# Pre-cast weights for the gate stages, and the down casts moved within the up projection

### What does this kernel compute?

```python
h = RMSNorm(r); q, k, v, f, u, g_attn, g_pool = split(h @ w_in + b_in)
A = attention(q, k, v, bias from cumulative log sigmoid(f), causal)
P = (trailing mean of u over 2/4/8/16 - u) @ pool_w * pool_scale
m = sigmoid(g_attn) * (A @ w_attn_o) + sigmoid(g_pool) * (P @ w_pool_o)
r = r + RMSNorm(m @ w_out)
a = causal_dwconv3(RMSNorm(r) @ w_up)          # 2 * 5632 columns
r = r + RMSNorm((gelu(a_gate) * a_val) @ w_down)
```

### Which lines change?

The gate, branch and output weights are cast once to bf16 copies in DRAM, by GpSimd's queue, in 32 steps that follow every second fill item from the first head on (1 M elements each). The gate stages then load these copies through ScalarE's queue, the first three sets and slabs through SyncE's. The 16 down casts follow every fifth unit from the 34th unit of the up projection on.

```diff
@@
     r1S = dt("r1S", [128, 3 * 16 * TW], "Internal")
     h2S = dt("h2S", [128, 3 * 8 * 4 * TN], "Internal", BF16)
     actS = dt("actS", [128, 3 * 22 * 4 * TN], "Internal", BF16)
+    wgS = dt("wgS", [16 * 128, 4096], "Internal", BF16)
+    wapS = dt("wapS", [16 * 128, 2048], "Internal", BF16)
+    woutS = dt("woutS", [16 * 128, 2048], "Internal", BF16)
     wdS = dt("wdS", [16 * 128, PART * 512], "Internal", BF16)
     c8S = dt("c8S", [8, L], "Internal")
 
@@
     put_pst = [sem("put_pst0"), sem("put_pst1")]
     got_r1p = sem("got_r1p")
     got_ur = [sem(f"got_ur{g}") for g in range(3)]
+    got_wg, got_wao = sem("got_wg"), sem("got_wao")
+    got_gsrc = [sem(f"got_gsrc{i}") for i in range(3)]
     got_wd, got_act = sem("got_wd"), [sem("got_act0"), sem("got_act1")]
     got_dsrc = [sem(f"got_dsrc{i}") for i in range(3)]
     put_act = [sem(f"put_act{g}") for g in range(3)]
@@
             n, w = NPAIR[i], SET[i]
             v = {1: 0, 5: 3, 6: 4, 2: 1, 7: 5, 4: 6, 3: 2}[which]
             sr, su, got = (dsrc[(w - SD0) % 3], dsum[(w - SD0) % 2], got_dsrc[(w - SD0) % 3]) if k_ == "D" else (
-                src[w % 3], sums[w % 2], got_src[w % 3])
+                src[w % 3], sums[w % 2], (got_gsrc if k_ == "G" else got_src)[w % 3])
             if which in (1, 2, 4):
                 wt = sr[:, {1: 0, 2: 1, 4: 3}[which] * n * 128:]
                 p.wait_ge(got, w)
@@
     UM = {m: ct for ct, m in UT.items()}
 
 
+    def issue_src(e, w):
+
+        r = UNITS[MEMBERS[w][0]][2] * 128
+        e.dma_start(out=src[w % 3][:], in_=wgS[r:r + 128, :]).then_inc(got_gsrc[w % 3], T.mark(got_gsrc[w % 3], w, 16))
+
+    def issue_slabP(e, n):
+
+        g, r = divmod(n, 32)
+        s_, w_, r0 = ("ap", wapS, r) if r < 16 else ("out", woutS, r - 16)
+        e.dma_start(out=slabP[n % 3][:], in_=w_[r0 * 128:(r0 + 1) * 128, :]).then_inc(
+            got_slabP[n % 3], T.mark(got_slabP[n % 3], (s_, g, r0), 16))
+
     def scalar_program(e):
         p = Port(e, T)
         p.wait_ge(got_cvec, 0)
@@
             turned(h, ti)
 
 
+        def load_gates(w):
+
+            if w >= SU0:
+                return
+            p.wait_ge(pe_done, ("P", w - 3, 7))
+            p.wait_ge(pe_done, ("P", w - 3, 4))
+            p.wait_ge(dve_done, ("sum", w - 3, 4))
+            issue_src(e, w)
+
+        def load_slabP(n):
+
+            if n >= 96:
+                return
+            g3, r3 = divmod(n - 3, 32)
+            p.wait_ge(pe_done, ("branch", g3 * 16 + r3, 1, 1) if r3 < 16 else ("mix", g3, r3 - 16, 1))
+            issue_slabP(e, n)
+
         def copy(i, m):
 
             p.wait_ge(pe_done, ("P", i, {1: 1, 2: 6, 3: 7}[m]))
@@
                     roots("ff norm", post[0][1])
                 if prev is not None:
                     done_21(prev)
+                if k == "G" and i >= 1:
+                    load_gates(i + 2)
+                if k == "G" and a >= 2:
+                    load_slabP(g * 32 + a + 1)
                 if i == D0 - 1:
                     load_down(D0)
                 elif i >= D0:
@@
                 done_21(i)
                 if kind(i) == "G":
                     gates(i)
+                    load_slabP(UNITS[i][1] * 32 + 17)
+                    load_slabP(UNITS[i][1] * 32 + 18)
                 else:
                     g, op = UNITS[i][1], UNITS[i][3]
                     for m in range(2):
@@
                             p.wait_ge(dve_done, ("h2", g - 1, 7))
                         e.activation(out=mix[:, oc, t * TN:(t + 1) * TN], in_=bank(5 + small_n(g, oc, t) % 3)[:, 0:TN],
                                      func=AF.Copy).then_inc(act_done, T.mark(act_done, ("mix", g, oc, t)))
+                    load_slabP(g * 32 + 19 + oc)
                     square_of(mix[:, oc, :], ("B", g), oc, "squares",
                               [(act_done, ("mix", g, oc, 0)), (act_done, ("mix", g, oc, 1))])
         roots("ff norm", 2)
@@
                 behind = MEMBERS[w - 2][-1] if d >= 2 else D0 - 1
             else:
                 s, o = src[w % 3], sums[w % 2]
-                p.wait_ge(got_src[w % 3], w)
+                p.wait_ge((got_gsrc if k == "G" else got_src)[w % 3], w)
                 behind = MEMBERS[w - 2][-1] if w >= 2 else None
             for x in which:
                 if behind is not None and d == 1:
@@
         p.wait_ge(pe_done, "c tr")
         p.wait_ge(put_c8, 0)
         cast_load(got_wv[1], 0, wv[1][:].rearrange("p k m -> p (k m)"), w_v[128:256, :])
+        def cast_gates(n):
+
+            r = slice(n // 2 * 128, (n // 2 + 1) * 128)
+            if n % 2 == 0:
+                cast_load(got_wg, n // 2, wgS[r, :], w_g[r, :])
+            else:
+                cast_load(got_wao, ("ap", n // 2), wapS[r, :], w_ap[r, :])
+                cast_load(got_wao, ("out", n // 2), woutS[r, :], w_out[r, :])
+
+        n_cast = 0
         for h in range(8):
-            for item in HEADS[h]:
+            for n_, item in enumerate(HEADS[h]):
                 after(item)
+                if n_ % 2 == 1 and n_cast < 32:
+                    cast_gates(n_cast)
+                    n_cast += 1
 
         def load_src(w, part):
 
             if w >= SD0:
                 return
             k, g, a, b = UNITS[MEMBERS[w][0]]
-            w_, r = {"G": (w_g, a), "U": (w_up, a)}[k]
+            if k != "U":
+                return
             c0, c1 = ((0, 3072), (3072, 4096))[part]
-            if w >= 3:
-                behind = MEMBERS[w - 3][-1]
-                if part == 0:
-                    p.wait_ge(pe_done, ("P", behind, 7))
-                    p.wait_ge(dve_done, ("sum", w - 3, 4))
-                else:
-                    p.wait_ge(pe_done, ("P", behind, 4))
-            else:
-                p.wait_ge(pe_done, ("F", FNUM["proj", 23, 5]))
-                p.wait_ge(put_h, 5)
+            behind = MEMBERS[w - 3][-1]
+            if part == 0:
+                p.wait_ge(pe_done, ("P", behind, 7))
+                p.wait_ge(dve_done, ("sum", w - 3, 4))
+            else:
+                p.wait_ge(pe_done, ("P", behind, 4))
             cast_load(got_src[w % 3], (w, "most") if part == 0 else w, src[w % 3][:, c0:c1],
-                      w_[r * 128:(r + 1) * 128, c0:c1])
+                      w_up[a * 128:(a + 1) * 128, c0:c1])
 
         def cast_down(n):
 
             cast_load(got_wd, n, wdS[n * 128:(n + 1) * 128, :], w_down[n * 128:(n + 1) * 128, :])
-
-        def load_slabP(n):
-            g, r = divmod(n, 32)
-            if g > 2:
-                return
-            if n >= 3:
-                g3, r3 = divmod(n - 3, 32)
-                p.wait_ge(pe_done, ("branch", g3 * 16 + r3, 1, 1) if r3 < 16 else ("mix", g3, r3 - 16, 1))
-            else:
-                p.wait_ge(pe_done, ("F", len(FORDER) - 1))
-            if r < 16:
-                cast_load(got_slabP[n % 3], ("ap", g, r), slabP[n % 3][:], w_ap[r * 128:(r + 1) * 128, :])
-            else:
-                cast_load(got_slabP[n % 3], ("out", g, r - 16), slabP[n % 3][:],
-                          w_out[(r - 16) * 128:(r - 15) * 128, :])
-
-        for i in range(3):
-            load_src(i, 0)
-            load_src(i, 1)
-        for n in range(3):
-            load_slabP(n)
 
         def merged(u):
 
@@
                     halo(i)
                 if new:
                     load_src(w + 2, 1)
-                if k == "U" and (i - U0) % 2 == 0 and 0 <= (i - U0) // 2 - 2 < 16:
-                    cast_down((i - U0) // 2 - 2)
+                late = i - U0 - 3 * EARLY
+                if k == "U" and late >= 0 and late % 5 == 0 and late // 5 < 16:
+                    cast_down(late // 5)
                 if k == "G" and a >= 2:
                     merged(i - 2)
-                    load_slabP(g * 32 + a + 1)
                 squares_beside_(i)
                 post_piece(i)
             elif step[0] == "flush":
@@
                 if k == "G":
                     merged(i - 1)
                     merged(i)
-                    load_slabP(g * 32 + 17)
-                    load_slabP(g * 32 + 18)
                 else:
                     for m in range(2):
                         sum_square("squares", ("C", g), 2 * b + m)
             else:
                 g = step[1]
                 for oc in range(16):
-                    load_slabP(g * 32 + 19 + oc)
                     sum_square("squares", ("B", g), oc)
         p.wait_ge(got_r1p, 0)
         for c in range(16):
@@
                         put_pool(it[1], it[2])
                     if it[:3] == ("proj", 23, 5):
                         first_operand(0)
+                        p.wait_ge(got_wg, 15)
+                        p.wait_ge(got_wao, ("out", 15))
+                        for w in range(3):
+                            issue_src(e, w)
                 if late and i >= late[0][0]:
                     m = late.pop(0)[1]
                     load_cq(m + 3)
@@
         for _, m in late:
             put_attention(m)
```

(3 more changed lines are left out.)

### What does the profiler show before the change?

The page is one execution under the profiler, slowest core; times in us unless marked ns, Lnnn a source line. Parts: engine busy times, 40 slices in busy tenths (PEclk is TensorE's granted clock), DMA queues, the critical chain, the costliest instruction groups (busy, mean ns, idle before and its releaser), DMA issues.

```text
span 3864.1 us, 61619 instructions; the slowest of 8 cores (3827.2 to 3864.1 us)
## 1 busy us (share of the span) xinstructions
PE 3276.0 (85%) x21614; PEld 2103.2 (54%) x21685; DVE 2367.9 (61%) x3504; ACT 1350.2 (35%) x2312; POOL 841.3 (22%) x936
## 2 busy tenths in 40 slices
PE   3589989964999798989877577999999998989894
PEld 1255555632665465656544344666666665656563
DVE  3555445533451864466177466888888875677766
ACT  2225555533223222322333233555555551211111
POOL 0010101131223632552352010110111100132324
PEclk9799999986999899999988788999999998999997
DMA  9832211105677878778679889333333315465553
GB/s 172 140 55 56 46 46 43 32 27 132 109 122 157 183 146 179 150 164 167 124 158 148 140 114 146 68 63 67 66 67 66 66 46 201 177 205 210 201 182 147
DMA packets 144878, 462.57 MB, mean 120 GB/s; under 512 B 15800, under 2 KB 57016, under 8 KB 134456
## 3 DMA queue, kind: packets, MB, share of 16 engines
q0 software_dynamic: 48800, 198.76, 32.4%
q1 hardware_dynamic: 88864, 190.66, 17.2%
q10 hardware_dynamic: 6912, 69.21, 4.9%
HBM read 574.95 MB, written 105.43 MB: 176 GB/s over the span
## 4 chain that ended last, share of the span: by engine, by line
PE 67%; DMA 11%; DVE 11%; issue 5%; POOL 3%; ACT 2%; DVEq 0%; SPq 0%; POOLq 0%; ACTq 0%
PE ps L644 43%; PE ps L454 7%; PE ps L724 5%; PE ps L676 5%; PE ps L461 3%; DMA src<-w_up 2%; DMA h2S<-h2c 2%; PE ps L587 2%; PE ps L516 1%; DMA xt<-x 1%; DMA pS<-pst 1%; DVE hT L1215 1%; DMA slabP<-w_out 1%; DVE da L1419 1%; POOL sA L1679 1%
## 5 line engine op out<-in xcount | busy, mean ns | idle before, releaser
L910 ACT ACTIVATE cp<-ps 128x344 f32<-128x344 f32 x684 | 310.3, 456 | 1176.2 <-PE ps L644 525.6
L644 PE MATMUL ps<-us,src 128*128 128x344 bf16 x2112 | 366.2, 318 | 93.1 <-ACT cp L910 92.7
L454 PE MATMUL ps<-hT,slabA 128*128 128x344 bf16 x2304 | 402.2, 318 | 18.6 <-ACT ub L812 12.6
L644 PE MATMUL ps<-ur,sums 128*128 128x344 bf16 x2112 | 358.5, 313 | 61.5 <-DVE up L1447 61.5
L644 PE MATMUL ps<-ur,src 128*128 128x344 bf16 x2112 | 363.2, 316 | 0.0
L1288 DVE TENSOR_TENSOR T<-ps,cq 128x512 f32<-128x512 f32 (+4 forms) x360 | 216.1, 604 | 227.6 <-PE ps L516 153.9
L874 ACT ACTIVATE PT<-T,negc 128x512 bf16<-128x512 f32 (+4 forms) x360 | 234.4, 654 | 290.8 <-DVE T L1288 130.4
L644 PEld LDWEIGHTS ps<-us,src 128*128 128x128 bf16 x2112 | 208.6, 100 | 209.4 <-issue 103.7
L1447 DVE TENSOR_TENSOR up<-ps,cp 128x344 f32<-128x344 f32 x396 | 202.0, 512 | 175.3 <-ACT cp L910 144.0
L454 PEld LDWEIGHTS ps<-hT,slabA 128*128 128x128 bf16 x2304 | 226.9, 100 | 139.0 <-issue 27.9
L644 PEld LDWEIGHTS ps<-ur,sums 128*128 128x128 bf16 x2112 | 208.8, 99 | 169.5 <-issue 64.1
(11 more groups left out here) (159 smaller groups left out, 5671.3 us busy)
## 6 DMA issues: line engine op xcount, KB each, us to landing
dsrc<-wdS ACTq DMA_DIRECT2D x48, 1408.0 KB, 6.4
src<-w_up POOLq DMA_DIRECT2D x55, 768.0 KB, 7.6
src<-w_g POOLq DMA_DIRECT2D x48, 768.0 KB, 9.0
slabP<-w_ap POOLq DMA_DIRECT2D x48, 512.0 KB, 7.4
slabP<-w_out POOLq DMA_DIRECT2D x48, 512.0 KB, 5.5
actS<-st SPq DMA_DIRECT2D x66, 344.0 KB, 3.2
wdS<-w_down POOLq DMA_DIRECT2D x16, 1408.0 KB, 22.9
xt<-x SPq DMA_DIRECT2D x6, 2752.0 KB, 26.9
```

The lines of the kernel that those rows point to most:

```text
L454: ins = e.matmul(bank(n % 2)[:, 0:TN], lhsT=slabA[slot_of(slab)][:, k, :], rhs=hT[:, k, t * TN:(t + 1) * TN], start=(k == 0), stop=(k == 15))
L644: ins = e.matmul(bank(bk)[:, 0:TN], lhsT=wt[:, k * 128:(k + 1) * 128], rhs=rhs, start=(k == 0 and which in (1, 5, 2)), stop=(k == n - 1), ...
L910: e.activation(out=cp[m - 1][:], in_=bank(i % 2)[:, 0:TN], func=AF.Copy).then_inc(act_done, T.mark(act_done, (f"copy {m}", i)))
```

### How long did it take before?

| what | value |
|---|---|
| time, median of 3 (lowest to highest) | 3876.53 us (3867.94 to 4165.99) |
| profiled execution: its time, its span (slowest core) | 3865.87 us, 3864.1 us |
| spans of the 8 cores; mean granted clock | 3827.2 to 3864.1 us; 0.929 to 0.934 |
| TensorE matmul, VectorE, ScalarE, GpSimd busy | 3276.0, 2367.9, 1350.2, 841.3 us |
| DMA share, 1000 to 1800 us (gate stages) | 0.78 to 0.80 |
| DMA share, 2000 to 2200 us / 2600 to 3000 us (up projection) | 0.89 to 0.94 / 0.32 |
| TensorE busy, 2000 to 2400 us / 2600 to 3000 us | 263.9 / 400.0 us |
| TensorE's waits for a w_out slab | 23.3 us, 3 times |
| down cast wdS<-w_down, issue to landing | 22.9 us (median of 16) |
| w_up set (768 KB part), w_g set (768 KB part) | 7.6 us, 9.0 us |
| gate stages of row blocks 1, 2, on the chain | 1251.8 to 1485 us, 1585.7 to 1825 us |

### Did it help?

Change in run time: +1.1%.

The changed kernel takes 1.0114 times the kernel before, 95% interval [1.0091, 1.0137]: 3,917.6 to 3,917.9 us where the kernel before takes 3,868 to 3,877 us. On a second chip the ratio was 1.0125 [1.0103, 1.0148].

What follows compares the result with a forecast made beforehand. The prediction took transfers to bound the start of the up projection, where the change acts first. Sum: 3,870 - 141 - 40 + 30 = 3,719 us, with 3,650 to 3,795 us holding it 8 times in 10.

Steps and rivals of the forecast that it cites:

- The failed step: Attention, first three heads: 33.6 MB of casts, 211 us of all engines, fill some 260 us; 25 us lost.
- The start of the up projection: First 33 units, 491 us against 270 us steady: 221 us lost, 80 us stay lost, 141 us saved.
- The gate stages: bf16 weight loads relieve slab waits and slow residual transfers in the gate stages: 40 us saved.
- The later down casts: Later up projection: casts meet engines at a share of 0.32 and TensorE without idle time; counted 0.
- The first slabs' new place: The first branch slabs now follow the branch inputs: 5 us lost.
- The strongest way to the other side: Casts starve attention for 198 us, only 170 us come back: about 3,898 us; no separate chance, within 2% had 0.09.

Runs made afterwards that it cites:

- both edits: Changed kernel with casts in pieces of 512 columns and a cast step after every fifth fill item, not every second: 3,828.1 us beside 3,868 to 3,874, 0.989.

### Why was the prediction wrong?

**Main cause.** The 32 steps of gate, branch and output casts in attention cost 179 us (first gate unit at 1,125.4 us instead of 946.3), more than the change gains elsewhere, 44 + 85 us. With those steps left out the first gate unit starts at 948.8 us, and the kernel takes 3,757 us (in another execution) beside 3,905, so the whole loss is theirs. They cost it through small transfers of SyncE's queue behind 13 KB cast packets. Its stores of attention and pooling output, in the median 1.7 to 2.1 us before, take up to 74 us, and ScalarE, with two staging tiles for each kind, stands in order behind them, 154 us in all instead of 34. Its loads of the broadcast rows, 3.5 us before, take up to 74 us too, and VectorE stands 59 us for them instead of not at all. These waits grew by 179 us together; they can overlap, so that is a check of the size and no proof. TensorE's own waits grew from 110 to 269 us. With the casts cut into short pieces the longest pooling store fell to 12 us at the same load, and attention got 61 us back; with the pieces also issued in fewer steps at a time it got 114 us back. The last 65 us are not explained in full.

**The failed step.** The prediction counted the casts at 6.3 us a megabyte, 211 us of all DMA engines in a stretch of 260, said that this fills the engines and that the pooling stores and broadcast rows bear it badly, and then put 25 us on it. Mechanism named, size missed sevenfold. Three things were wrong in the sizing:

- The rate. 6.3 us was an average over the whole kernel. From 270 to 720 us queue 0 was busy 0.75 x 450 us for 40.9 MB, 8.3 us a megabyte, so 33.6 MB are 277 us: more than the 260 that I gave them.
- The pace. Cast steps were read as following the items in time. GpSimd has no wait at most items and sends several at once. With one step for each five items instead of two, attention was still 103 us longer.
- The price. A wait of the chain isn't priced by engine share. A double-buffered store through an in-order engine is priced by how long it takes to land, times the stores in a row. The first twelve pooling stores in a row took 96 us in the changed kernel and 19 in the kernel before.

The trace of the kernel before already had a row for this price, beside the down casts at the start of the up projection. Small stores of SyncE's queue are three of the longest pieces of its chain there (start us, length us, what):

```profile
2107.51 34.08 DMA h2S<-h2c
...
2152.96 22.00 DMA h2S<-h2c
2177.17 24.16 DMA h2S<-h2c
```

With only the down casts moved away, the longest of these stores took 10.3 us instead of 34.1.

**The start of the up projection**, forecast 141 us shorter by taking the down casts out: 85 us. The direction and the cause were right (that edit alone gives 0.977 of the kernel before, and the stretch goes from 477 to 391 us on core 0). The forecast left 350 us, TensorE's 270 us for 33 units plus 80 us of residual work, and 391 us were needed: the 80 us were too few. What was read as TensorE waiting 18 us at a time for w_up was the length of that load on the chain; TensorE's own waits there are for ScalarE's and VectorE's results, at most 12.1 and 26.9 us, and it was VectorE's sums that waited for w_up, 44 us in five times. VectorE, which the prediction named only as a reason for the 80 us, is the busiest engine of the stretch, 325 us; TensorE is busy 320 us and not 270, at a granted clock of 0.93. The windows of the kernel before and of the one with the down casts alone (first busy time TensorE, third VectorE):

```profile
1931.00:2408.00 477.00, 335.44 (x2001) 206.71 (x1999) 324.91 (x424) 162.12 (x270) 110.06 (x141) 0.85 0.85 145
```

```profile
1932.00:2323.00 391.00, 319.94 (x2003) 200.90 (x2001) 324.47 (x424) 159.80 (x270) 104.18 (x126) 0.93 0.59 121
```

VectorE's 325 us bound the stretch from below and leave 66 us of it open; some of these are its waits for ScalarE's copies, 27 us, and for the operand ur, 13 us.

**The gate stages**, forecast 40 us shorter with bf16 loads on another queue: 44 us (974 to 985 us over the 8 cores before, 929 to 948 us in the changed kernel). The sum was right, and with only the down casts moved it did not come, so the loads brought it. Its parts were not quite those forecast: TensorE's waits for slabs fell from 31 to 12 us, and a wait of 17 us for pooling data at the first gate unit, which the prediction did not name, went away. **The later down casts**, forecast free: the rest of the kernel is 1,455.6 us before and after. Right. **The first slabs' new place**, forecast 5 us: TensorE waits 4.9 us for the first slab, which the 44 us already contain.

The strongest way to the other side had been named with its mechanism, casts that starve attention for 198 us, at 3,898 us. That is nearly what happened: 179 us, and 3,918 us. It had been given a small chance because its price came by analogy from the up projection, while my 25 us came from no row at all; the analogy was the better evidence. That its total came within 20 us is in part luck: it had 19 us too many lost in attention and 41 us too many coming back, and the two errors partly cancel.

### What carries over to other kernels?

Moving bulk transfers out of a crowded stretch into a quiet one is priced by the shortest-buffered small transfer that lives in the quiet one: look for stores and loads that now land in 2 us with two buffers behind an in-order engine, and ask what becomes of them at ten times that. If the bulk transfers already run somewhere in the trace, read there how long the small ones take beside them. Background transfers need a pace in time and not only a place in the program (a wait on work done would give it; that was not tried here), and short pieces, but few enough that the issuing engine isn't stopped. And look at the busiest engine in a stretch before setting its floor, not only at the one that bounds the steady part.

### What did the runs show of the hardware?

- Beside casts of whole rows, two queues with work shared the DMA engines packet for packet, 399 to 400 in 45 us, though one's packets were 13 KB and the other's 0.6 KB. Beside casts in pieces it was 1,214 to 267 in 12.4 us, with two stores under way; why is not shown. f32 to bf16 casts from DRAM to DRAM came in packets of 12 to 13 KB (whole rows) and of 1.0 to 1.1 KB (512 columns), 1.7 to 1.8 and 0.15 us each. The pieces are a little dearer: from 270 to 650 us queue 0 was busy 0.828 of the time for 37.75 MB with whole rows, 8.3 us a megabyte, and 0.884 for 37.34 MB with pieces, 9.0 us.
- Attention's own traffic is small in bytes (share 0.19) and still the sensitive part.
- Some of VectorE's steps of the convolution are slower beside GpSimd's additions of residual and squares. In the changed kernel from 2,066 to 2,240 us, with GpSimd adding for 62 us:

```profile
L1516 DVE SCALAR_TENSOR_TENSOR cv<-up,cvec,cv 128x688 f32<-128x688 f32 x12 | 20.8, 1735 | 0.0
L1509 DVE SCALAR_TENSOR_TENSOR cg<-up,cvec,cg 128x688 f32<-128x688 f32 x12 | 19.5, 1629 | 1.2
```

and from 2,600 to 2,800 us, without:

```profile
L1509 DVE SCALAR_TENSOR_TENSOR cg<-up,cvec,cg 128x688 f32<-128x688 f32 x25 | 23.4, 934 | 2.6
...
L1516 DVE SCALAR_TENSOR_TENSOR cv<-up,cvec,cv 128x688 f32<-128x688 f32 x25 | 23.2, 928 | 0.0
```

  1,735 ns against 928 ns for the same operation. With a third such step, 1,497 against 925 ns, the excess over these twelve each is 25 us of VectorE's 325, an estimate from these rows. A fourth step of the same form took 934 ns in both stretches. The Trainium skill, "SBUF — State Buffer", section "Who interferes with whom", has it that GpSimd and VectorE contend for one pair of SBUF ports, under an exclusive lock. The trace agrees in direction; no run here took GpSimd's additions away.
- Left open: the 65 us that attention stays longer with both edits, of which TensorE's waits for pooling products show 47; a price of the casts by their share of the engines is not excluded for them. Neither casts that wait on TensorE's progress nor more staging tiles were tried.
